# The levels of the triangular inverse as small tiles, cached values weighed on TensorE, log gates summed earlier, and a new order in the attention

**Trace summary.** How to read it: one execution, slowest core, us unless ns; L and a number is a source line. 1 busy time by engine, 2 the same in 40 slices (tenths; PEclk the granted TensorE clock), 3 DMA queues, 4 the chain that set the end, 5 groups by cost and what they waited for, 6 DMA issues and landing times.

```text
span 532.7 us, 9512 instructions; the slowest of 8 cores (522.2 to 532.7 us)
## 1 busy us (share of the span) xinstructions
PE 499.1 (94%) x3839; PEld 479.3 (90%) x3839; DVE 273.5 (51%) x650; ACT 192.8 (36%) x334; POOL 124.6 (23%) x153
## 2 busy tenths in 40 slices
PE   6999998999999999999982999999999999999993
PEld 5999997989899999999952689989999999999993
DVE  3856989546782313132358464256554665662001
ACT  5583977259665421020232432235223100002110
POOL 2131211131254111588816001032000000000000
PEclk8799999999999999999997899999999999999998
DMA  8960222201222322200392004005888888887702
GB/s 232 281 201 1 81 80 79 81 15 65 80 79 80 94 66 66 94 1 1 39 224 39 1 1 159 1 1 191 326 263 277 284 299 294 288 308 237 247 1 40
DMA packets 29387, 69.22 MB, mean 130 GB/s; under 512 B 11176, under 2 KB 14000, under 8 KB 28960
## 3 DMA queue, kind: packets, MB, share of 16 engines
q1 hardware_dynamic: 28880, 64.38, 38.1%
q0 software_dynamic: 320, 4.23, 2.5%
q10 hardware_dynamic: 144, 0.01, 0.0%
HBM read 65.90 MB, written 2.72 MB: 129 GB/s over the span
## 4 chain that ended last, share of the span: by engine, by line
PE 83%; DVE 6%; ACT 5%; issue 2%; DMA 2%; DVEq 1%; ACTq 0%; SPq 0%
PE ps L1062 15%; PE ps L187 11%; PE ps L188 10%; PE ps L189 10%; PE ps L1078 7%; PE ps L653 3%; PE ps L930 3%; PE ps L998 2%; DVE logf L1687 2%; PE ps L804 2%; PE ps L1016 2%; DMA k_fox<-in_x 2%; PE ps L1029 1%; PE ps L941 1%; PE ps L715 1%
## 5 line engine op out<-in xcount | busy, mean ns | idle before, releaser
L187 PE MATMUL ps<-x_hi,w_hi 128*128 128x342 f32 x384 | 125.7, 327 | 0.2 <-POOL w_lo L529 0.2
L188 PE MATMUL ps<-x_lo,w_hi 128*128 128x342 f32 x384 | 123.0, 320 | 0.0
L189 PE MATMUL ps<-x_hi,w_lo 128*128 128x342 f32 x384 | 122.8, 320 | 0.0
L1062 PE MATMUL ps<-h_ffn,dense_ring 128*128 128x131 f32 (+1 forms) x704 | 79.4, 275 | 0.0
L1062 PEld LDWEIGHTS ps<-h_ffn,dense_ring 128*128 128x128 f32 x704 | 79.2, 191 | 0.0
L187 PEld LDWEIGHTS ps<-x_hi,w_hi 128*128 128x128 f32 x384 | 72.7, 189 | 0.8 <-issue 0.4
L188 PEld LDWEIGHTS ps<-x_lo,w_hi 128*128 128x128 f32 x384 | 72.7, 189 | 0.4
L189 PEld LDWEIGHTS ps<-x_hi,w_lo 128*128 128x128 f32 x384 | 72.7, 189 | 0.0
L529 POOL TENSOR_TENSOR w_lo<-ring,w_hi 128x1024 fp32r<-128x1024 f32 x15 | 37.3, 2486 | 132.5 <-ACT w_hi L1088 132.5
L1417 DVE SCALAR_TENSOR_TENSOR kv_gdn<-ext,gconv,kv_gdn 128x1028 f32<-128x1028 f32 x24 | 41.9, 1748 | 5.8 <-ACT kv_gdn L1088 4.6
L1078 PE MATMUL ps<-f_act,dense_ring 128*128 128x129 f32 x352 | 39.5, 274 | 0.0
(11 more groups left out here) (317 smaller groups left out, 843.5 us busy)
## 6 DMA issues: line engine op xcount, KB each, us to landing
dense_ring<-in_units SPq DMA_DIRECT2D x70, 512.0 KB, 5.6
ring<-in_units SPq DMA_DIRECT2D x32, 512.0 KB, 5.4
v_fox<-in_x SPq DMA_DIRECT2D x2, 684.0 KB, 12.1
owned<-in_x SPq DMA_DIRECT2D x1, 1368.0 KB, 19.5
k_fox<-in_x SPq DMA_DIRECT2D x2, 342.0 KB, 5.9
k_fox<-in_x SPq DMA_DIRECT2D x1, 684.0 KB, 8.4
consts<-in_consts SPq DMA_DIRECT2D x1, 600.5 KB, 14.3
v_fox<-in_x_own SPq DMA_DIRECT2D x1, 536.0 KB, 18.6
```

The costliest lines, as they stand in the source:

```text
L187: pe.matmul(out, w_hi, a_hi, start=first, stop=False)
L188: pe.matmul(out, w_hi, a_lo, start=False, stop=False)
L189: return pe.matmul(out, w_lo, a_hi, start=False, stop=last)
L1062: mm = pe.matmul(ps[:, 2 * (f % 2) + y, 0:cols.stop - cols.start], slot(u)[:, k], h_ffn[:, k, cols], start=k == 0, stop=k == KC - 1)
```

**Starting point.**

- time, median of 3 runs: 537.47 us (537.22 to 537.62)
- time of the profiled execution: 534.45 us
- its span, slowest core (5): 532.7 us (all cores 522.2 to 532.7)
- PE busy, its weight loads: 499.1 us (94%), 479.3 us (90%)
- DVE, ACT, POOL busy: 273.5 us (51%), 192.8 us (36%), 124.6 us (23%)
- chain that ended last: PE 83%, DVE 6%, ACT 5%, issue 2%, DMA 2%
- granted TensorE clock, core 5: 0.976

**Reference program.**

```python
# Fox heads
lf = log_sigmoid(ff + b_forget)
cum = cumsum(concat([past_lf, lf]))
s = einsum('bqhd,bkhd->bhqk', q, k) * scale + (cum_q[..., :, None] - cum_k[:, :, None, :])
p = softmax(where(mask, s, NEG_BIG)); out = einsum('bhqk,bkhd->bqhd', p, v)
# gated delta heads: in every chunk a unit lower triangular system is solved
lhs = where(strict, beta * kk * decay, 0) + eye(c)
sol = triangular_solve(lhs, concat([v * beta, k * beta * exp(gcum)]), lower=True, unit_diagonal=True)
# then a chain over the chunks
v_new = u_i - w_i @ s
o = qd_i @ s + qk_i @ v_new
s = s * gl_i + kd_i.T @ v_new
# then
x = x + concat(fox_out, o) @ w_out
x = x + (silu(dwconv3(h2 @ W_gate) + b) * (h2 @ W_up)) @ w_down
```

**Patch.**

- **Inverse levels.** Each level works on tiles of 32 x 32 (first level) or 64 x 64 (second) instead of whole 128-wide chunks; a head's first level has two such tiles a chunk and product. The turned blocks come from DVE transposes (`inv_n`) instead of PE's; masks, GpSimd's `set_odd` and ACT's even columns are gone. PE alternates between one head's `below` and another's `joined` products.
- **Cached values.** PE forms eight products (stationary: 32 columns of weights, moving: 512 values) into bank 5, in four strips of 32 rows; DVE masks the result into `v_sum`. The loads of the output weights into the ring now wait for this product.
- **Log gates.** `own_score`, the running sum of the gathered log gates, stands ahead of the halo's maximum on DVE.
- **Attention.** PE weighs pair p-1 ahead of pair p+1's scores instead of after the second transpose. The small halo copies go from DVE to ACT. Maxima, results and past scores are in another order on DVE.
- **Projection.** `key_sums(1)` comes after the first group of ("gk", 2) instead of after ("gq", 2).

```diff
-KEY_SUMS_AFTER = {("gq", 1): (0,), ("gq", 2): (1,)} | {("gv", h): (h,) for h in range(2, GH)}
+KEY_SUMS_AFTER = {("gq", 1): (0,), } | {("gv", h): (h,) for h in range(2, GH)}
...
+        def z_bank(h):
+
+            return ps[:, 2 * h + 1 if h < GH - 1 else 1]
+
+        def x_bank(lev, h):
+
+            return ps[:, 2 * h, 256:512] if lev == 0 else ps[:, 2 * h]
+
+        def z_tile(lev, h):
+
+            return z_t[:, h, 0:256] if lev == 0 else z_t[:, h, 512:1024]
...
-            def set_odd(h, lev):
-                w = LEVELS[lev]
-                odd = z_t[:, h].rearrange("p (c n two w) -> p c n two w", c=NBLK, two=2, w=w)[:, :, :, 1]
-                src = ident.rearrange("p (n two w) -> p n two w", two=2, w=w)[:, :, 1].unsqueeze(1).broadcast_to([P, NBLK, P // (2 * w), w])
-                pool.tensor_copy(odd, src).then_inc(odd_set, 1)
-
-            for lev in range(len(LEVELS) - 1):
-                for h in range(GH):
-                    if lev:
-                        pool.wait_ge(x_done, of_head(lev - 1, h))
-                    else:
-                        pool.wait_ge(S["p_turned"], FH - 3 + h)
-                    set_odd(h, lev)
-                    if (lev, h) == (0, 0):
-                        pool.wait_ge(x_loaded, 16 * NB)
-                        pool.wait_ge(row_dve.sem, row_dve.at("scored"))
-                        gather("cache_v", past, "v_in")
...
+                    if (kind, h, g) == ("gk", 2, 0):
+                        pe.wait_ge(S["small_raw"], 1)
+                        pe.wait_ge(S["k_rstd"], sums_read(0))
+                        key_sums(1)
...
                 turn_probs(2 * p)
+                if p:
+                    weigh(p - 1)
                 if p + 1 < FT4:
                     scores(p + 1)
                 else:
@@ -902,66 +899,77 @@
                         pe.wait_ge(S["exp_ready"], 2 * p + s + 1)
                         done(turn_chunks(2 * s, k_gdn[1 + s]))
                 turn_probs(2 * p + 1)
-                if p:
-                    weigh(p - 1)
                 if p == 2:
                     self_scores()
+            turn_maxima()
             weigh(FT4 - 1)
             done(turn_chunks(4, k_gdn[3]))
-
-
-            HALFP = P // 2
-            pe.wait_ge(S["fox_out"], FT4)
-            KEYS_IN = (1, 2, 3, 0)
-            def turn(lev, h):
-                if lev:
-                    pe.wait_ge(x_out, of_head(lev - 1, h))
+            spread_maxima()
+
+
+            def below(lev, h):
+
+                if lev == 0:
+                    if h == 0:
+                        pe.wait_ge(x_loaded, 16 * NB)
+                        pe.wait_ge(n_loaded, NB - 1)
+                        row_need(row_dve, "keys2")
+                    if h == 2:
+                        row_need(row_dve, "keys3")
+                    if h == GH - 1:
+                        pe.wait_ge(S["fox_out"], FT4)
                 else:
-                    pe.wait_ge(x_loaded, 16 * NB)
-                    row_need(row_dve, f"keys{KEYS_IN[h]}")
+                    if h == 0:
+                        row_need(row_pool, "n_zero")
+                    pe.wait_ge(x_out, 2 * (h + 1))
+                    pe.wait_ge(n_out, h + 1)
                     if h == GH - 1:
-                        row_need(row_dve, "inverse")
-                turn_chunks(2 * h, inv_t[:, h]).then_inc(turned, 1)
-
-            def below(lev, h):
-
-                pe.wait_ge(even_out, of_head(lev, h))
-                for c in range(NBLK):
-                    mm = pe.matmul(ps[:, 2 * h, c * HALFP:(c + 1) * HALFP], a_t[:, h, c * P:(c + 1) * P], x_even[:, h, c * HALFP:(c + 1) * HALFP], start=True, stop=True)
-                mm.then_inc(z_done, 1)
+                        pe.wait_ge(z_out, of_head(1, 0))
+
+            def below_chunk(lev, h, c):
+
+                w = LEVELS[lev]
+                for e in range(0, P, 2 * w):
+                    even, odd = slice(e, e + w), slice(e + w, e + 2 * w)
+                    out = ps[odd, 2 * h, c * w:(c + 1) * w] if lev == 0 else z_bank(h)[odd, c * w:(c + 1) * w]
+                    mm = pe.matmul(out, a_t[even, h, c * P + e + w:c * P + e + 2 * w], inv_n[even, h, c, 0:w], start=True, stop=True)
+                return mm
 
             def joined(lev, h):
 
                 pe.wait_ge(z_out, of_head(lev, h))
-                if LEVELS[lev] < HALFP:
-                    pe.wait_ge(odd_set, of_head(lev, h))
-                for c in range(NBLK):
-                    cols = slice(c * P, (c + 1) * P)
-                    if LEVELS[lev] < HALFP:
-                        mm = pe.matmul(two[:, SEQ * h + c * P:SEQ * h + (c + 1) * P], z_t[:, h, cols], inv_t[:, h, cols], start=True, stop=True)
-                    else:
-                        even, odd = slice(c * P, c * P + HALFP), slice(c * P + HALFP, (c + 1) * P)
-                        mm = pe.matmul(two[0:HALFP, SEQ * h + odd.start:SEQ * h + odd.stop], z_t[:, h, even], inv_t[:, h, odd], start=True, stop=True)
-                mm.then_inc(x_done, 1)
+
+            def joined_chunk(lev, h, c):
+
+                w = LEVELS[lev]
+                for e in range(0, P, 2 * w):
+                    even, odd = slice(e, e + w), slice(e + w, e + 2 * w)
+                    mm = pe.matmul(x_bank(lev, h)[even, c * w:(c + 1) * w], z_tile(lev, h)[odd, c * w:(c + 1) * w],
+                                   inv_t[odd, h, c * P + e + w:c * P + e + 2 * w], start=True, stop=True)
+                return mm
 
             items = [(lev, h) for lev in range(len(LEVELS)) for h in range(GH)]
             for i in range(len(items) + 2):
                 if i < len(items):
-                    turn(*items[i])
-                if i == 2:
-                    spread_maxima()
-                if 0 <= i - 1 < len(items):
-                    below(*items[i - 1])
-                if i == 1:
-                    turn_maxima()
+                    below(*items[i])
                 if i >= 2:
                     joined(*items[i - 2])
-                if i == 2:
+                for c in range(NBLK):
+                    if i < len(items):
+                        mm = below_chunk(*items[i], c)
+                        if c == NBLK - 1:
+                            mm.then_inc(z_done, 1)
+                    if i >= 2:
+                        mm = joined_chunk(*items[i - 2], c)
+                        if c == NBLK - 1:
+                            mm.then_inc(x_done, 1)
+                if i == 3:
                     row_sums()
...
+            def past_values():
+                row_need(row_act, "exp")
+                pe.wait_ge(S["v_in"], 16)
+                for half_of in range(2):
+                    for g in range(NB):
+                        mm = pe.matmul(ps[g * BASE:(g + 1) * BASE, 5], s_dec[:, 4 * half_of:4 * half_of + 4].rearrange("p a h -> p (a h)"), past[:, 4 * half_of + g],
+                                       start=half_of == 0, stop=half_of == 1, skip_group_check=True)
+                done(mm)
...
             def turned_out(n):
-                act.wait_ge(S["p_turned"], n + 1)
                 if n >= 4:
                     act.wait_ge(S["pv_done"], n // 2 - 1)
+                copy(prob_t[:, n % 4, :, 0:HALO], halo_pt[:, :, n * HALO:(n + 1) * HALO])
+                act.wait_ge(S["p_turned"], n + 1)
                 copy(prob_t[:, n % 4, :, HALO:], chunked(two[:, 4 * 512:6 * 512])).then_inc(S["pt_act"], 1)
...
-            def even_columns(lev, h):
-                w = LEVELS[lev]
-                act.wait_ge(turned, of_head(lev, h))
-                even = two[:, SEQ * h:SEQ * (h + 1)].rearrange("p (n two w) -> p n two w", two=2, w=w)[:, :, 0]
-                copy(x_even[:, h].rearrange("p (n w) -> p n w", w=w), even, -1.0).then_inc(even_out, 1)
-
-            def odd_columns(lev, h):
-                w = LEVELS[lev]
-                act.wait_ge(x_done, of_head(lev, h))
-                odd, new = (a.rearrange("p (n two w) -> p n two w", two=2, w=w)[:, :, 1] for a in (inv_t[:, h], two[:, SEQ * h:SEQ * (h + 1)]))
-                rows = slice(0, P if w < P // 2 else w)
-                copy(odd[rows], new[rows]).then_inc(x_out, 1)
-
-            items = [(lev, h) for lev in range(len(LEVELS)) for h in range(GH)]
-            for i in range(len(items) + 2):
-                if i < len(items):
-                    even_columns(*items[i])
-                if i == 2:
-                    row_need(row_dve, "below")
-                    act.activation(s_dec[:], s_dec[:], ACT.Exp).then_inc(row_act.sem, 1)
-                if i >= 2:
-                    odd_columns(*items[i - 2])
-
+            row_need(row_dve, "below")
+            act.activation(s_dec[:], s_dec[:], ACT.Exp).then_inc(row_act.sem, 1)
+            for lev, w in enumerate(LEVELS):
+                for h in range(GH):
+                    act.wait_ge(x_done, of_head(lev, h))
+                    for e in range(0, P, 2 * w):
```

(170 more changed lines are left out.)

**After the run.** Faster: a run takes 1.2% less time than it did.

The changed kernel takes 531.16 us (median of 4 runs, 528.7 to 533.1) against 537.35 us: a ratio of 0.9875 with a 95% interval of 0.983 to 0.9919, so it is 1.3% faster. The profiled execution took 528.7 us.

The account below looks back on a forecast made before the run. The prediction took the kernel to be bound by TensorE and summed inverse -15, cached values +2 and attention +1 (6 us lost, about 5 gained) to -12 to -13 us: 525 us, range 518 to 531.

Parts of the forecast that it names:

- Inverse: Inverse levels on PE: without 64 transposes and wide products, 384 small passes take about 21 us with hand-overs; gain 15 us.
- The rival of 550 us: Inverse levels: each of 384 small passes costs 121 ns, 46 us against 36; time 550 us; slower given 0.05.
- Values weighed by PE: Chunk chain: weighing cached values on PE adds eight 512-column products, costing 2 us; POOL's sums and DVE's weighing weren't waited for.
- Weighing ahead of the scores: Attention: PE stands about 2 us per pair and 1 us for the previous result's bank, some 6 us lost.
- Log gates early: Attention, DVE: running sum held DVE 9.86 us; earlier it delays first maxima some 3.5 us, leaving about 5 us gain.
- Feed-forward: After the chain: the FFN and its weight loads start earlier by the summed gain, 12 to 13 us.

**Why the prediction had the direction and nearly twice the gain.**

The prediction was 525 us, 12.4 us less than before, with a range of 518 to 531. Measured were 531.16 us, 6.2 us less, by the median of four runs a hair above the range's end; the three runs that the ratio uses have 529.9 us, 7.4 us less and inside it. The main cause of the result: the inverse levels became 14.0 us shorter (36.4 to 22.4 us on PE), and the weighing of the previous pair's values, moved ahead of the next pair's scores, took about 5 us of that back; with the weighing put back alone the kernel took 524.75 us. The values product in the chain took 1.6 us.

- **Inverse, forecast -15 us: the total right, its parts not, so the close sum is partly luck.** The forecast had 17 to 24 us of passes and 21 us with hand-overs, and 22.4 us were measured. At the full granted clock the 32-column passes were much cheaper than the 30 to 60 ns taken for them: 14 to 21 ns where tiles of one size follow each other (64 passes of both products in 0.9 us); at half of it, with the sizes apart, they took 31 ns. In their place 16 chunks in which 64 x 64 tiles alternate with 32 x 32 tiles took 9.8 us, most of it at half the granted clock; with the sizes apart the same chunks took 5.6 us, though other parts of that kernel lost it again (532.36 us). The Trainium skill (TensorEngine Tiling (Array Packing), Key Properties) says that a change of the tiling mode, not only of the tile, drains TensorE; the 9.8 against 5.6 us agree with it. The rival of 550 us, in which each small pass costs the 121 ns of a full-width one, is out.
- **Values weighed by PE, forecast +2 us: right.** The product took 1.85 us, and chain and output projection went from 47.6 to 49.2 us. Nothing waited for GpSimd's sums before.
- **Weighing ahead of the scores, forecast +6 us: right in mechanism, near in size partly by luck.** Behind the second transpose ScalarE has to copy and to take an exponential, 1.03 and 1.11 us, before PE can turn the next pair; the weighing used to fill that time. After the change PE stands 2.2 and 1.0 us there for pairs 2 and 3, and 0.8 and 1.3 us ahead of the last two weighings. The forecast left out the clock, which fell to half behind some of these waits: eight transposes took 1.97 us instead of 1.09, the 32 weighing passes 3.40 instead of 1.78. Between the slowest cores with the weighing ahead and with it put back, the attention differs by 6.0 us (62.4 and 56.4 us), of which PE's waits are 3.0 us (12.5 and 9.5 us); the rest lies in two stretches of 3.4 us at half clock. The forecast's sum had waits alone. The whole kernel differs by 5.2 us (529.9 and 524.75 us). Moved alone in the kernel before, the same edit cost 10.4 us (547.04 against 536.62).
- **Log gates early (their running sum ahead of the first maxima on DVE), forecast -5 us: this step failed.** In the kernel with the weighing put back they gain 1.8 us (524.75 against 526.52). With the weighing ahead no price came out: 528.7 to 533.1 us with early gates, 524.8 to 535.42 us with the gates put back. Only alone in the kernel before was it 3.8 us (533.46 against 537.25). Three things were taken too lightly. The gather lands late, and the first transposes behind it started up to 4.4 us later, not 3.5. In the wait PE's clock fell to half, so that the transposes and scores from 279.6 to 286.1 us took 6.5 us instead of 4.2. And behind the scores ScalarE's 1.03 us copy stands ahead of the exponential, which the long DVE wait had hidden. On core 0 the third transpose (the first of the second pair of heads) starts 29.3 us after the projection; before, on core 5, it was 30.1, and a gain of 5 us would have made it 25.1. Other cores start earlier than core 0 did (from 15.1 us on instead of 19.5), so this is the account of the slowest. The additions were slow before beside GpSimd's weighing of keys: the four that ran beside its four products (9.26 us in all) took about 2.23 us each, the other three 0.17 us, as did all seven when no product ran. The Trainium skill (SBUF — State Buffer, SBUF: two separate sides) says that a DVE operation with two SBUF inputs and a GpSimd operation that reads SBUF take a shared port pair from each other for a whole instruction; these rows agree.
- **A term that was missing.** With both edits, the weighing and the gates, put back the kernel takes 526.52 us, 10.7 us less than the 537.25 us before, where the forecast's inverse and values terms give 13 and their measured sizes 12.4. DVE has more to do before it takes the result that frees the bank of the last weighing: ahead of the keys of two heads, which stood there before too, it now has a second sum of past scores, a block transpose and the sample row's scores. PE waits 2.3 us there instead of 0.9, and from the last head's transposes to the end the attention is 1.6 us longer (8.2 against 6.6 us). The forecast had such a wait only as a part of the weighing's cost.
- **Feed-forward, forecast to start earlier as a whole: its length stayed** by the median (130.3 and 130.4 us). In the run with the weighing put back it took 132.3 us by the median; PE is busy throughout and the added time lies behind its last product, in the last store (9.4 us on core 2 there from the final product's write to the end, 5.6 us on core 5 before). Why that store is longer wasn't tried.

**What to carry to other kernels.**

Before moving work ahead in an in-order engine, ask what it was covering: here 2.3 us of weighing stood over another engine's copy and exponential, and moving it cost about 5 us in one kernel and 10 in the other. Small tiles can pay (here they and the 64 transposes that fell away with them gave 14 us), but group products by tile size, and keep products that use different tiles of the same size beside each other. A wait taken off the critical path is worth only the distance to the next one, and the clock that TensorE may lose in the next one belongs in the sum.

**What the runs showed that was not expected.**

- **Half clock with PE fully busy.** While PE ran small tiles without a gap, the granted clock stood at 0.50, the 1.2 GHz level, from 329.4 to 343.0 us; the kernel before kept 1.00 in the same stage with wide tiles. Windows of the changed kernel, core 0:

```profile
324.00:328.00 4.00, 2.49 (x189) 2.26 (x182) 2.66 (x9) 1.01 (x3) 0.00 (x0) 1.00 0.03 6
328.00:330.00 2.00, 2.00 (x24) 1.51 (x24) 0.84 (x2) 0.75 (x2) 0.00 (x0) 0.84 0.03 8
330.00:334.00 4.00, 4.00 (x41) 2.91 (x40) 1.13 (x2) 0.75 (x2) 0.00 (x0) 0.50 0.00 0
334.00:338.00 4.00, 4.00 (x42) 2.85 (x40) 0.15 (x1) 0.00 (x0) 0.00 (x0) 0.50 0.02 4
338.00:342.00 4.00, 4.00 (x73) 4.00 (x70) 2.35 (x6) 1.60 (x4) 0.00 (x0) 0.50 0.00 0
342.00:346.00 4.00, 3.32 (x39) 3.18 (x39) 0.39 (x1) 2.11 (x6) 0.00 (x0) 0.87 0.00 0
```

  PE had gaps from 324 to 328 us (2.49 of 4 us busy), then small tiles without a gap. One chunk of alternating sizes took 0.43 us at the full clock and 0.645 at half. The clock came back at 343.0 us, while 64 x 64 passes still ran and 1.9 us ahead of the chain's first wide product; with the two sizes apart it came back only in the chain, at 353.4 us on core 7. Whether the gaps or the small tiles keep it down was not told apart.
- **Edits that don't add up.** The early gates were worth 3.8 us alone and 1.8 us in the changed kernel with the weighing put back, and the weighing's place 10.4 us alone and about 5 us in the changed kernel. That each moves waits which the other hides is a likely reason and was not shown by itself.
